# A decoder step's final state vector turned by TensorE and stored as four rows, with both state stores issued earlier

## The edit

The vector `n` is turned by one TensorE transpose from 128 partitions x 4 into 4 partitions x 128, copied out of PSUM by ScalarE into the free tile `vtok`, and stored as four rows of 512 bytes. The store of `C` and the store of `n` now stand in front of the last tile's two stores in SyncE's order. Two names join the engines' step counters.

```diff
@@ STEPS
-        "qc_ps smean_ps nnew_ps svar_ps fold_y_ps fold_sum_ps fold_hT_ps"),
+        "qc_ps smean_ps nnew_ps svar_ps fold_y_ps fold_sum_ps fold_hT_ps final_n_ps"),
...
-        "fold_squares fold_rstd fold_hT "
+        "fold_squares fold_rstd fold_hT final_n_ready "
@@ ScalarE, after the loop over tiles
             tile_h2T(NC_ - 3, P)
             head_rstd(NC_ - 1)
+            act.wait_ge(step("final_n_ps"), after("final_n_ps"))
+            act.activation(vtok[0:H, 0:DH], ps[0:H, 0, 0:DH], ACT.Copy).then_inc(step("final_n_ready"), 1)
             tile_h2T(NC_ - 2, P)
@@ TensorE, after the loop over tiles
             pe.wait_ge(sem("n2_ready"), 4 * NC_)
             out_conv(NC_ - 1)
+            pe.transpose(ps[0:H, 0, 0:DH], caug[:, :, DH], ident[:, :]).then_inc(step("final_n_ps"), 1)
             heads_turned(NC_ - 1)
@@ SyncE, after the loop over tiles
-            store_tile(sp, NC_ - 1)
             sp.wait_ge(step("mlstm_done"), after("mlstm_done"))
             load(C_p.rearrange("h d e -> d h e"), caug[:, :, 0:DH], "state_out")
-            load(n_p.rearrange("h d -> d h"), caug[:, :, DH], "state_out")
+            sp.wait_ge(step("final_n_ready"), after("final_n_ready"))
+            load(n_p, vtok[0:H, 0:DH], "state_out")
+            store_tile(sp, NC_ - 1)
             moe_loads(sp)
```

## What the kernel has to compute

```python
def step(carry, xs):                       # one chunk of 128 tokens, per head
    C, n, m = carry
    ...
    C_new = decay[..., None, None] * C + jnp.einsum('bhs,bhsd,bhse->bhde', wl, kc, vc)
    n_new = decay[..., None] * n + jnp.einsum('bhs,bhsd->bhd', wl, kc)
    return (C_new, n_new, m_new), h

x = x + g1[:, None] * (jnp.concatenate([hm, hc], axis=-1) @ w_out)
h2 = rms_norm(x, norm2_g) * (1 + sc2[:, None]) + sh2[:, None]
moe = hier_moe(h2, ...)                    # 4 groups of 8 experts, top 1 group, top 2 experts in it
x = x + g2[:, None] * moe
# outputs, among others: C_prompt (1, 1, 4, 128, 128), n_prompt (1, 1, 4, 128)
```

## Where the time went without the edit

| | |
|---|---|
| median of 3 executions | 1028.01 us (1026.76 to 1029.86) |
| the profiled execution, its own time | 1023.58 us |
| its span | 1021.8 us |
| granted TensorE clock, mean | 0.945 of full speed |
| busy: TensorE matmul (PE) | 899.3 us (88%) |
| busy: VectorE (DVE) | 757.3 us (74%) |
| busy: ScalarE (ACT) | 499.6 us (49%) |
| busy: GpSimd (POOL) | 191.1 us (19%) |
| chain that ended last | PE 76%, DVE 8%, DMA 7%, ACT 4%, rest 5% |

### One profiled run, no edit

How to read it: one execution, slowest core, us unless ns; L and a number is a source line. 1 busy time by engine, 2 the same in 40 slices (tenths; PEclk the granted TensorE clock), 3 DMA queues, 4 the chain that set the end, 5 groups by cost and what they waited for, 6 DMA issues and landing times.

```text
span 1021.8 us, 12968 instructions
## 1 busy us (share of the span) xinstructions
PE 899.3 (88%) x4994; PEld 739.4 (72%) x4994; DVE 757.3 (74%) x1030; ACT 499.6 (49%) x634; POOL 191.1 (19%) x152
## 2 busy tenths in 40 slices
PE   4499999989999999999998945999999999989800
PEld 2298998979999885556665544888888888868700
DVE  4541389978988565666756656999999999888667
ACT  5451221221222174324211225788888888878467
POOL 1100000000000000000000003354444333457234
PEclk9799999999999999999999957999999999999955
DMA  8962710111211072111213188999999999979474
GB/s 341 352 262 84 324 57 27 42 41 17 68 42 45 1 254 69 62 68 44 86 57 123 48 214 355 394 384 385 378 382 377 386 392 390 410 301 412 169 320 195
DMA packets 66074, 213.46 MB, mean 209 GB/s; under 512 B 14824, under 2 KB 36312, under 8 KB 48078
## 3 DMA queue, kind: packets, MB, share of 16 engines
q1 hardware_dynamic: 55070, 195.70, 51.1%
q0 software_dynamic: 10944, 16.94, 4.4%
HBM read 199.25 MB, written 34.64 MB: 229 GB/s over the span
## 4 chain that ended last, share of the span: by engine, by line
PE 76%; DVE 8%; DMA 7%; ACT 4%; issue 4%; SPq 1%; POOL 1%; POOLq 0%; DVEq 0%; ACTq 0%
PE ps L2218 27%; PE ps L1660 15%; PE ps L1057 11%; PE ps L1680 7%; PE ps L1647 3%; DMA eraw<-in_w_up 2%; DMA wada<-in_w_ada 2%; PE ps L2185 2%; PE ps L1098 1%; DMA expert_results<-ysb,scur 1%; SPq L1723 1%; DVE elo L1509 1%; DMA xg<-h_scratch,glists 1%; PE ps L1217 1%; PE ps L1001 1%
## 5 line engine op out<-in xcount | busy, mean ns | idle before, releaser
L1509 DVE TENSOR_TENSOR elo<-eraw,ehi 128x2048 fp32r<-128x2048 f32 x72 | 161.4, 2283 | 0.0
L2107 DVE SCALAR_TENSOR_TENSOR z<-z,wdT 128x1024 f32<-128x1024 f32 x120 | 146.2, 1282 | 0.8
L1391 ACT ACTIVATE ehi<-eraw 128x2048 fp32r<-128x2048 f32 x72 | 134.1, 1909 | 16.3 <-DMA eraw<-in_w_gate 12.3
L2218 PE MATMUL ps<-hhi,whi 128*128 128x344 f32 x576 | 125.1, 326 | 10.5 <-ACT hhi L1947 7.6
L1925 ACT ACTIVATE z<-ps 128x1032 f32<-128x1032 f32 x24 | 24.8, 1034 | 209.7 <-PE ps L2218 209.7
L2218 PE MATMUL ps<-hhi,wlo 128*128 128x344 f32 x576 | 123.5, 323 | 0.0
L2218 PE MATMUL ps<-hlo,whi 128*128 128x344 f32 x576 | 123.0, 322 | 0.0
L1057 PE MATMUL ps<-wout,z 128*128 128x512 f32 x256 | 113.3, 595 | 1.9 <-DVE z L848 1.0
L2218 PEld LDWEIGHTS ps<-hhi,whi 128*128 128x128 f32 x576 | 98.5, 192 | 13.3 <-issue 13.2
L2218 PEld LDWEIGHTS ps<-hhi,wlo 128*128 128x128 f32 x576 | 98.7, 191 | 0.0
L2218 PEld LDWEIGHTS ps<-hlo,whi 128*128 128x128 f32 x576 | 97.2, 190 | 0.0
(11 more groups left out here) (398 smaller groups left out, 1522.0 us busy)
## 6 DMA issues: line engine op xcount, KB each, us to landing
eraw<-in_w_gate SPq DMA_DIRECT2D x36, 1024.0 KB, 13.7
eraw<-in_w_up SPq DMA_DIRECT2D x36, 1024.0 KB, 16.7
draw<-in_w_down SPq DMA_DIRECT2D x36, 1024.0 KB, 17.4
wada<-in_w_ada SPq DMA_DIRECT2D x24, 1024.0 KB, 15.1
wraw<-in_w_in SPq DMA_DIRECT2D x12, 1024.0 KB, 5.4
y<-expert_results SPq DMA_DIRECT2D x3, 2048.0 KB, 15.8
xt<-in_x_prompt SPq DMA_DIRECT2D x8, 512.0 KB, 11.0
wout<-in_w_out SPq DMA_DIRECT2D x2, 2048.0 KB, 9.9
```

The source lines that it names most:

```text
L1391: act.activation(ehi[:, s % 2, i, :, :], eraw[:, s, i, :, :], ACT.Copy).then_inc(sem("ehi_ready"), 1)
L1509: dve.tensor_tensor(elo[:, s, i, :, :], eraw[:, s, i, :, :], ehi[:, s % 2, i, :, :].bitcast(F32), ALU.subtract)\
L2107: dve.scalar_tensor_tensor(out=z[:, GB0 + b, PAD:SC], in0=z[:, U0 + b, w:w + T], scalar=wdT[:, b, w:w + 1], in1=z[:, GB0 + b, PAD:SC], op0 ...
L2218: mm = pe.matmul(ps[0:n, bank + c, 0:TW], w(k), h[:, k, c * TW:(c + 1) * TW], start=first, stop=last)
```

## Expected

The prediction took a chain of waits through the first gather, then mostly TensorE, as the bound. Gather 5.8 us less, one transpose 0.15 us more: sum -5.6 us, 1022.4 us, 8 in 10 within 1018.5 to 1026.0.

## Timing with the edit

The kernel now needs 0.78% less time.

| | before | changed |
|---|---|---|
| median, executions timed side by side | 1030.25 us (1026.76 to 1035.35) | 1022.38 us (1020.42 to 1023.80) |
| ratio | | 0.9922, 95% interval 0.9896 to 0.9949 |
| profiled execution, its own time | 1023.58 us | 1022.85 us |
| its span | 1021.8 us | 1021.1 us |
| granted TensorE clock, mean | 0.945 | 0.943 |

The kernel became faster by 0.8%, about 8 us. Stretches have to be compared, not spans.

A forecast was written before the change was run, and what follows sets the result against it.

The forecast's parts named there:

- The mechanism: Before the first expert: 512 single elements delay six 1 MB weight loads into the first gather, costing it about 5.8 us.
- The gather's term: First token gather, on the chain of waits: alone it takes about 2.7 us instead of 8.52, 5.8 us less.
- The path behind the gather: From the first gather to the kernel's end: mostly TensorE, so the 5.8 us shift should reach the end.
- The earlier issue: State stores issued near 581 us, while SyncE waits: weight loads start about 1.4 us earlier, over near 607 us.
- The prediction's way to a slower kernel: Earlier weight loads collide with last tile's normalised-row store; gather 3 us later, still 8.52 us; about 1031 us; slower: 0.04.

## Review

### Why the prediction was right

**The main cause, shown.** The kernel became faster by 0.8% (ratio 0.9922, interval 0.9896 to 0.9949; 1022.38 us) because the state vector is stored as four rows instead of 512 single elements. With the rows alone, both state stores left behind the last tile's stores, the kernel took 1021.05 us (ratio 0.9920, 0.9902 to 0.9939).

**The mechanism: right.** The prediction said that the elements hold up the weight loads of the first two experts, which then collide with the first token gather, a step on the chain of waits. Before, the elements took 10.8 us to land and the core moved only 9 to 56 GB/s from 596 to 604 us; the gather took 8.52 us. After, the loads stream at about 420 GB/s, end near 611 us (forecast: 607), ahead of the gather's issue at 612.08, and the gather takes 3.45 us. With the loads of the changed kernel held back by a wait, no element in the way, the gather took 8.34 us and the kernel 1029.86 us, all of the gain gone. The Trainium skill's page "DMA: Bandwidth & Descriptors", section "Specifications", says that transfers of under 512 B miss line rate, and that the DMA engine does a read-modify-write for them. The trace agrees as far as speed goes (2 KB in 10.8 us as 4-byte elements), and no run here shows the reading and writing back.

**The gather's term: mis-sized.** It was to fall by 5.8 us, to the 2.7 us of a 512 KB store. It fell by 5.07 us: a gather with no loads beside it takes 3.3 to 3.5 us, not 2.7. The store was no model for it: the first two gathers of the changed kernel together moved only about 0.31 MB in 4.4 us (five slices of 0.875 us at 47, 94, 98, 94 and 19 GB/s).

**The path behind the gather: too simple.** The prediction let the whole saving reach the end, since the path there was "mostly TensorE". TensorE gave part of it back. All 5.07 us were still there when it transposed the first expert's gated product; then the next eight transposes and 24 products on the chain took 7.95 us instead of 6.37, at a granted clock of 0.50 from 632 to 634 us and 0.75 from 634 to 636, where it had been 1.00 before the change. From the gather's issue to the first down product 3.47 us were saved, not 5.07.

**What the sum lacked: the end of the expert stage.** There the DMA engines are 97 to 100% busy, and weights can run late. In two traces of the kernel before ScalarE waited 2.1 and 6.2 us for them and the 32 experts took 261.4 and 263.3 us behind the first down product; in the changed kernel it was 1.3 us and 261.0, with the rows alone 0 and 260.1. Before, the loads of experts 2 and 3 also started late, since they wait for the first two gathers: 20.3 and 19.2 us ahead of the first down product in its two traces, against 21.5 us in the changed kernel. Holding only these loads back by 2.5 us in the changed kernel, with a free first gather, brought ScalarE's waits to 8.5 us, that stage to 264.2 us and the kernel to 1028.83 us. Holding them 4.1 us cost less (262.5 and 1026.02 us), so the cause is shown, but not the rule for its size.

**The earlier issue: worth nothing measured.** The prediction counted 1.4 us of earlier start as part of the way to a free gather. The loads did start 1.43 us sooner after the last store, but with rows they are done before the gather in either order. With both stores only moved to the front, the vector still as elements, the kernel took 1026.24 us (ratio 0.9970, 0.9939 to 1.0001): the elements then delayed the store of the last tile but one's normalised rows to 11.43 us, and the gather was issued 3.36 us later. The prediction's way to a slower kernel, earlier weight loads that collide with the last tile's store of normalised rows, did not come about: that store landed in 2.9 us against 2.7 before.

**The size: in part luck.** The forecast was 5.6 us less, the measured gain is about 8 us (5.3 to 10.7 by the interval). The time of 1022.4 us was met within 0.1 us because the kernel before, timed beside the changed one, took 1030.25 us and not the 1028.01 from which the forecast counted. The terms that the prediction had are worth some 3.5 us in the traces; the expert stage, which it didn't have, adds 0.4 to 3.2 us (261.40 and 263.28 against 261.01 and 260.09). The rest isn't settled. Executions of the kernel before have a mean granted clock of 0.940 (median; traced ones 0.945 and 0.942), those of the changed kernel 0.943. Before, executions at 0.940 took 1028.7 us on average and those at 0.931 took 1036.3, so a little under 1 us goes with each 0.001. At equal clock the two kernels differ by 3 to 5 us (1028.4 against 1023.6 at 0.942, 1024.1 against 1020.9 at 0.945). So the rest goes along with the clock. In the traces much of such differences lies ahead of the place of the change: from the start to the store of the last tile but one's normalised rows it is 580.5 to 583.4 us, shortest where the granted clock was 1.00 from 300 to 500 us. Where the executions without a trace lose their time, and whether the change has a part in it, isn't shown.

### What to carry to other kernels

A store of 2 KB can hold up the megabytes behind it: here its single elements kept the core at 9 to 56 GB/s for 8 us, in which loads at the 400 GB/s and more that follow in the same trace would move some 3 MB. Look for few bytes that land late, beside slices of high DMA share and hardly any GB/s, and make rows of them. Moving such a store was no cure here, since it slowed the transfer in flight at the new place. When a transfer leaves the critical path, look twice at what comes after: here a fall of TensorE's granted clock took 1.6 us back, and an almost full DMA stage later changed the gain by some more.

### What the runs showed of the hardware

- The first gather of an expert's tokens took 3.28 to 3.50 us with no weight loads in flight and 8.34 to 8.54 us with them, in every trace.
- The state vector's 512 elements held up a transfer issued before them, too: with both state stores moved to the front, a 512 KB store issued 0.4 us ahead of them took 11.43 us to land, against 4.6 us in the changed kernel, where the vector goes as rows.
- TensorE's granted clock was 0.50, its lower level, from 600 to 620 us in every kernel traced, while it was busy 0.03 to 5.35 us in ten. The shorter wait of the changed kernel did not keep it up.
- Holding the loads of experts 2 and 3 back by 2.5 us in the changed kernel brought its time to 1028.83 us, 6.5 us more, with the DMA engines 98 to 99% busy from 640 to 900 us. Its trace shows 3.1 us of that in the expert stage.
